# Attention scores by full-row matmuls of 512 columns, with the queries stored beside zeros, in place of pairs of half-row matmuls of 256 columns

## The chip, the cores and the metric

The kernel runs as one program on the 8 cores of one Trainium2 chip (two dies of four cores). The time is the device time of the slowest core, in microseconds (us). Each core takes one half of one latent sequence (1024 of its 2048 tokens) and two whole context sequences of 256 tokens; nothing is sent between cores. Engines are named as in the profile: PE (TensorE matmuls), PEld (TensorE weight loads), DVE (VectorE), ACT (ScalarE), POOL (GpSimd), SP (SyncE).

## The reference, cut to what matters

One layer: adaLN-modulated input `h`, projections of it, differential attention with 8 heads beside a retention branch, gates, an output projection and a LayerNorm. The part that the change touches is the attention:

```python
qa = qa.reshape(b, n, N_HEADS_A, 2, DK_A)      # DK_A = 64: two query/key halves m = 0, 1 per head
ka = ka.reshape(b, n, N_HEADS_A, 2, DK_A)
if ctx is not None:                            # latent tokens: rotary, and 256 cached context keys in front
    qa, ka_rot = _apply_rope(qa, cos, sin), _apply_rope(ka, cos, sin)
    k_all = concatenate([ctx_k, ka_rot], axis=1)
s = einsum('bqhmd,bkhmd->bmhqk', q, k) * DK_A ** -0.5     # scores of half m use only the 64 numbers of half m
p = softmax(s, axis=-1)
w = p[:, 0] - lam * p[:, 1]
out = einsum('bhqk,bkhd->bqhd', w, v)                     # DV_A = 128
```

The two halves of a head must not be mixed: the score of half 0 contracts over 64 numbers, that of half 1 over the other 64.

## The kernel before, in words

The program has stages that every engine runs in the same order, with a barrier between them (`meet`: an engine increments its own semaphore and waits for those of the other four):

- setup and LayerNorm (0 to about 201 us): `sp_ln`, `pool_ln`, `dve_ln`, `act_ln`, `pe_ln`. In `pool_ln` POOL waits for the last copy of the cached values (`cvb`), issues the weight load of head 1, sets three small pieces of SBUF to one, waits for them (L495) and goes to the barrier.
- attention (about 201 to 783 us): `pe_attn` and its siblings, described below.
- retention, and the gates and the output (to 1331 us). The change touches neither.

The attention of a core has 8 heads. Queries and keys stand in SBUF with the feature on the partition (partitions 0 to 63 hold half 0 and 64 to 127 half 1) and the token in the row: `qT` (1536 query tokens, 512 of them context) and `kT` (2560 key tokens), two buffers each, one for the head at work and one for the next. The 1536 queries are 6 groups `g` of 256. Groups 0 and 1 are the two context sequences and read 256 keys each; groups 2 to 5 are latent and read 2304 keys. A step (`gs`, 304 of them, 38 a head) takes 256 keys, as two blocks `j` of 128, against 256 queries:

- `scores` (L747): two blocks `j` times two halves `m`, four matmuls of 64 rows by 128 columns of weights (`kT`) and 256 moving columns (`qT`), into two PSUM banks, one for each `m`. Steps alternate between two such pairs of banks.
- ACT takes the exponential of both banks, 1024 columns, in one instruction (L832), into one of three buffers `E`.
- `products` (L763): eight matmuls with a block of `E` as weights and the 129 columns of `vS` (128 values and a one, which gives the softmax sum) moving, gathered in two PSUM banks over all steps of a group. At the end of a group DVE reads them out (`fin`, L929) before the first products of the next group may write.

PE's order is written out: products of step gs, scores of step gs + 2, then what `plan_attention` lists for that step in `PLAN2.post[gs]`. That list spreads the projections of the next head (16 units of 8 parts: 512-column matmuls at L742, or 128-column ones at L739) evenly over the steps of this head; a step gets about 3 parts, the last step of a group about 6. Head 7, the last, has no next head, so its steps hold only products, scores and the small transposes (`turn`, L783). The units of head 0 come ahead of all steps.

A unit of kind `qr` or `kr` is one that gets the rotary embedding (2 of queries and 4 of keys for each head): DVE shuffles it out of PSUM (L925) and multiplies it by the cosines (L926), POOL multiplies the shuffled copy by the sines (L991) and adds both into `qT` or `kT` (L997). The buffers `rs` and `r1` between them are double, so DVE waits for the add of two units earlier (L924). The context queries (unit `q`) need no rotation; DVE copies them (L901).

## Time and profile before

| | |
|---|---|
| median of 3 runs | 1329.77 us (1329.26 to 1332.37) |
| the profiled execution | 1332.14 us, span of its slowest core (core 1) 1331.1 us |
| spans of the 8 cores | 1313.5 to 1331.1 us, mean granted clock 0.904 to 0.913 |
| PE busy | 1052.3 us, 79% of the span, 9224 matmuls |
| DVE, ACT, POOL busy | 564.9, 570.1, 381.6 us |
| chain that ended last | PE 61%, DVE 10%, issue 8%, DMA 7%, ACT 6%, POOL 5% |
| L759, scores | 1216 matmuls (1088 on `kT`, 128 on `ckT`) |
| L778, products | 2432 matmuls |
| L832, exponential | 304 instructions of 1024 ns |

How to read it: times of rows are in us from the start of the span, all of the slowest core. A row of the timeline gives start, duration, engine, line, operation, output <- inputs, and how many instructions are merged into it; what stands in square brackets is how long the engine sat idle before it and whose end released it. The duration of one matmul includes the way through the array, so a burst of matmuls is best read from the starts of successive bursts. PEclk is TensorE's granted clock: 1.00 is 2.4 GHz and 0.50 is 1.2 GHz.

### The profile page before, as it was taken

How to read it: one execution, taken by the hardware profiler on the slowest of the kernel's cores; microseconds unless marked ns; L12 is line 12 of the kernel's file. 1: busy time of each engine (PE TensorE's matmuls, PEld its weight loads, DVE VectorE, ACT ScalarE, POOL GpSimd, SP SyncE). 2: the span in 40 equal slices, each digit the busy share in tenths (PEclk: the TensorE clock that was granted, in tenths of full speed). 3: DMA queues.
4: the chain of work that ended last, by engine and by line, in shares of the span. 5: the costliest groups of instructions: out<-in, count | busy, mean ns of one | idle time of the engine just before them, and what ended most of it. 6: DMA issues, size and time to landing. Idle time of an engine off the chain costs nothing.

```text
span 1331.1 us, 26254 instructions; the slowest of 8 cores (1313.5 to 1331.1 us)
## 1 busy us (share of the span) xinstructions
PE 1052.3 (79%) x9224; PEld 648.5 (49%) x9224; DVE 564.9 (42%) x1543; ACT 570.1 (43%) x827; POOL 381.6 (29%) x511
## 2 busy tenths in 40 slices
PE   1353338399999999999999779999999729999992
PEld 0033224156565656565656457666667514444441
DVE  0035524454545463636364323544444511123664
ACT  0024420456565656565655743445544521211211
POOL 3500004141515151505050100222121137622545
PEclk9655558699999999999999989999999959999997
DMA  7933332201101020202000301111110066666864
GB/s 142 131 75 110 95 142 49 32 10 22 29 16 34 11 40 10 38 13 33 17 2 17 49 1 29 29 25 29 29 30 5 9 147 159 91 94 111 143 152 149
DMA packets 55592, 78.25 MB, mean 59 GB/s; under 512 B 4004, under 2 KB 45734, under 8 KB 55078
## 3 DMA queue, kind: packets, MB, share of 16 engines
q0 software_dynamic: 40192, 37.75, 20.3%
q1 hardware_dynamic: 15272, 38.80, 8.7%
q8 instruction: 78, 1.28, 0.4%
q14 instruction: 50, 0.41, 0.1%
HBM read 102.76 MB, written 11.53 MB: 86 GB/s over the span
## 4 chain that ended last, share of the span: by engine, by line
PE 61%; DVE 10%; issue 8%; DMA 7%; ACT 6%; POOL 5%; SPq 1%; DVEq 0%; ACTq 0%; POOLq 0%
PE PS L1427 12%; PE PS L742 10%; PE PS L778 10%; PE PS L1139 7%; PE PS L759 6%; PE PS L739 4%; PE PS L1144 3%; DMA s_WG<-wg 2%; PE PS L1412 2%; ACT s_E L832 2%; DMA s_XT<-xs 2%; DMA s_wm<-w_mod 1%; DVE s_oa L939 1%; ACT s_XN L555 1%; DVE s_st L506 1%
## 5 line engine op out<-in xcount | busy, mean ns | idle before, releaser
L832 ACT ACTIVATE s_E<-PS 128x1024 bf16<-128x1024 f32 x304 | 308.6, 1024 | 180.9 <-PE PS L759 180.0
L778 PE MATMUL PS<-s_vS,s_E 128*128 128x129 bf16 x2176 | 169.8, 221 | 34.0 <-ACT s_E L832 28.2
L778 PEld LDWEIGHTS PS<-s_vS,s_E 128*128 128x128 bf16 x2176 | 141.2, 98 | 85.1 <-issue 51.1
L742 PE MATMUL PS<-s_hTa,s_WA 128*128 128x512 bf16 x576 | 159.4, 388 | 14.5 <-POOLq L362 12.3
L1019 POOL TENSOR_TENSOR s_ss<-s_ss,s_eps 128x2 f32<-128x2 f32 x48 | 10.1, 209 | 341.8 <-DVE s_o L943 341.8
L759 PE MATMUL PS<-s_qT,s_kT 64*128 64x256 bf16 x1088 | 107.3, 276 | 0.0
L1427 PE MATMUL PS<-s_hTa,s_WG 128*128 128x512 bf16 x384 | 88.6, 385 | 17.8 <-DMA s_WG<-wg 17.8
L1139 PE MATMUL PS<-s_WR,s_hTa 128*128 128x256 bf16 x768 | 94.6, 279 | 8.0 <-ACT s_qpl L1228 6.9
L585 PE MATMUL PS<-s_ident,s_XN 128*128 128x128 f32 x160 | 38.6, 424 | 58.4 <-ACT s_XN L555 58.4
L1139 PEld LDWEIGHTS PS<-s_WR,s_hTa 128*128 128x128 bf16 x768 | 73.6, 100 | 21.4 <-issue 9.2
L742 PEld LDWEIGHTS PS<-s_hTa,s_WA 128*128 128x128 bf16 x576 | 45.4, 99 | 75.6 <-issue 48.8
L991 POOL TENSOR_TENSOR s_rs<-s_rs,s_ropeS 128x512 f32<-128x512 f32 x48 | 60.9, 1269 | 43.6 <-DVE s_rs L925 43.5
L1427 PEld LDWEIGHTS PS<-s_hTa,s_WG 128*128 128x128 bf16 x384 | 37.8, 99 | 64.8 <-issue 21.5
L585 PEld LDWEIGHTS PS<-s_ident,s_XN 128*128 128x128 f32 x160 | 31.5, 223 | 66.6 <-issue 66.6
L1449 ACT ACTIVATE s_ta<-PS,s_bgTh 128x512 f32<-128x512 f32 x24 | 16.5, 687 | 103.5 <-PE PS L1427 103.5
L1488 DVE SCALAR_TENSOR_TENSOR s_ta<-s_ta,PS 128x512 f32<-128x512 f32 x24 | 16.5, 688 | 103.5 <-PE PS L1427 103.0
L424 PE MATMUL PS<-s_wm,s_silT 128*2 128x512 bf16 x48 | 19.7, 585 | 51.4 <-DVE s_silT L444 28.2
L1544 POOL TENSOR_TENSOR s_mT<-s_ta,s_tr 128x512 bf16<-128x512 f32 x24 | 30.2, 1259 | 86.4 <-DVE s_tr L1492 86.2
L1144 PE MATMUL PS<-s_hTa,s_WR 128*128 128x512 bf16 x192 | 45.0, 378 | 12.7 <-ACT s_onr L1243 12.1
L1277 DVE TENSOR_TENSOR s_kd<-PS,s_kdcol 128x256 bf16<-128x256 f32 x48 | 20.3, 422 | 81.3 <-PE PS L1139 81.3
L739 PE MATMUL PS<-s_WA,s_hTa 128*128 128x128 bf16 x768 | 53.0, 220 | 1.1 <-DVE s_tza L917 1.1
L1336 POOL COPY s_qk<-s_qk 128x256 bf16<-128x256 bf16 x24 | 9.5, 397 | 153.1 <-ACT s_qk L1218 153.1
(185 smaller groups left out, 1867.3 us busy)
## 6 DMA issues: line engine op xcount, KB each, us to landing
s_WG<-wg POOLq DMA_DIRECT2D x16, 1024.0 KB, 11.4
s_XT<-xs SPq DMA_DIRECT2D x20, 512.0 KB, 4.2
s_WA<-wa POOLq DMA_DIRECT2D x8, 1024.0 KB, 9.0
s_wm<-w_mod POOLq DMA_DIRECT2D x48, 128.0 KB, 7.4
s_WR<-wr POOLq DMA_DIRECT2D x8, 768.0 KB, 7.5
s_X<-xs SPq DMA_DIRECT2D x12, 512.0 KB, 6.6
y<-s_Z SPq DMA_DIRECT2D x12, 512.0 KB, 3.0
s_Z<-w_out SPq DMA_DIRECT2D x8, 512.0 KB, 9.8
```

The lines of the kernel that those rows point to most:

```text
L585: ins = pe.transpose(t.PS[:, kt, tt * 128:(tt + 1) * 128], t.XN[g % 3][:, kt * 128:(kt + 1) * 128], t.ident)
L739: ins = pe.matmul(PS[:, b, t4 * 128:(t4 + 1) * 128], lhsT=hcols(t, kt, tt * 128, 128), rhs=W[:, kt, c0:c0 + 128], start=(kt == 0), stop=(k ...
L742: ins = pe.matmul(PS[:, b, :], lhsT=W[:, x, c0:c0 + 128], rhs=hcols(t, x, a * 512, 512), start=(x == 0), stop=(x == 7))
L759: ins = pe.matmul(PS[:, (gs % 2) * 2 + m, j * 256:(j + 1) * 256], lhsT=kap[64 * m:64 * m + 64, :], rhs=t.qT[i][64 * m:64 * m + 64, q0:q0 + ...
L778: ins = pe.matmul(PS[:, 4 + qt, m * 256:m * 256 + 129], lhsT=E[:, m, j, qt * 128:(qt + 1) * 128], rhs=vap, start=(kp == 0 and j == 0 and m ...
L832: act.activation(out=t.E[gs % 3], in_=PS[:, b:b + 2, :].rearrange("p m (j q) -> p m j q", j=2), func=AF.Exp, scale=0.125).then_inc(s.ex, 1)
L991: pool.tensor_tensor(out=t.rs[ri % 2], in0=t.rs[ri % 2], in1=t.ropeS[:, (a - 1) * 512:a * 512], op=ALU.mult).then_inc(s.rope_m, 1)
L1139: ins = pe.matmul(PS[:, b, t2 * 256:t2 * 256 + 256 - c0], lhsT=hcols(t, kt, tt * 128, 128), rhs=t.WR[i][:, kt, c0:256], start=(kt == 0), s ...
L1144: ins = pe.matmul(PS[:, b, :], lhsT=t.WR[i][:, kt, 256:384], rhs=hcols(t, kt, a * 512, 512), start=(kt == 0), stop=(kt == 7))
L1412: ins = pe.matmul(PS[:, 6 + hf, :], lhsT=t.mT[:, kt, tt * 128:(tt + 1) * 128], rhs=W[:, kt, hf * 512:(hf + 1) * 512], start=(kt == 0), sto ...
L1427: ins = pe.matmul(PS[:, u % NB4, :], lhsT=W[:, kt, q * 128:(q + 1) * 128], rhs=src[:, kt, tg * 512:(tg + 1) * 512], start=(kt == 0), stop= ...
L1544: pool.tensor_tensor(out=t.mT[:, j, tg * 512:(tg + 1) * 512], in0=t.ta[n % 2], in1=t.tr[n % 2], op=ALU.add).then_inc(s.g_m, 1)
```

## The change

The query buffer gets another form. `qz` holds, for each of the 6 groups, two blocks of 256 columns: in block `m` only the 64 partitions of half `m` hold queries, the other 64 partitions hold zeros. One matmul with all 128 rows of a key block as weights and the 512 columns of a group moving then gives the scores of both halves, since the zeros take out the other half. A step has two such matmuls (one for each block `j`, each into one whole PSUM bank) where it had four. `E` is laid out as `[j, m, query]` where it was `[m, j, query]`. The zeros are written once, by four POOL memsets of 64 partitions by 6 x 256 elements ahead of the first barrier, each waiting for the one before. What was written to `qT` by one instruction is written to `qz` by two, one for each half: DVE's copy of unit `q`, and POOL's add for `qr` units, with a wait for each of the two. The semaphore `rope_add` now counts two for each unit.

```diff
-    t.qT = [p2.alloc(f"qT{i}", [128, NQ_TOK], BF16) for i in range(2)]
+    t.qz = [p2.alloc(f"qz{i}", [128, 6, 2, 256], BF16) for i in range(2)]
...
-    pool.wait_ge(s.memset, 8)
+    for i in range(2):
+        pool.wait_ge(s.memset, 8 + 2 * i)
+        pool.memset(t.qz[i][0:64, :, 1, :], 0.0).then_inc(s.memset, 1)
+        pool.wait_ge(s.memset, 9 + 2 * i)
+        pool.memset(t.qz[i][64:128, :, 0, :], 0.0).then_inc(s.memset, 1)
+    pool.wait_ge(s.memset, 12)
     meet(pool, s, 1, "pool")
...
-            for m in range(2):
-                ins = pe.matmul(PS[:, (gs % 2) * 2 + m, j * 256:(j + 1) * 256], lhsT=kap[64 * m:64 * m + 64, :],
-                                rhs=t.qT[i][64 * m:64 * m + 64, q0:q0 + 256], start=True, stop=True)
+            ins = pe.matmul(PS[:, (gs % 2) * 2 + j, :], lhsT=kap, rhs=t.qz[i][:, g, :, :], start=True, stop=True)
...
-                                    lhsT=E[:, m, j, qt * 128:(qt + 1) * 128], rhs=vap,
+                                    lhsT=E[:, j, m, qt * 128:(qt + 1) * 128], rhs=vap,
...
         if kind == "q":
-            dve.tensor_copy(out=t.qT[i][:, 0:512], in_=PS[:, b, :]).then_inc(s.u_dve, 1)
+            for m in range(2):
+                ins = dve.tensor_copy(out=t.qz[i][64 * m:64 * m + 64, 0:2, m, :],
+                                      in_=PS[64 * m:64 * m + 64, b, :].rearrange("p (g q) -> p g q", g=2))
+            ins.then_inc(s.u_dve, 1)
...
             if ri >= 2:
-                dve.wait_ge(s.rope_add, ri - 1)
+                dve.wait_ge(s.rope_add, 2 * (ri - 1))
...
-        dst = (t.qT if kind == "qr" else t.kT)[i][:, a * 512:(a + 1) * 512]
-        pool.tensor_tensor(out=dst, in0=t.r1[ri % 2], in1=t.rs[ri % 2], op=ALU.add).then_inc(s.rope_add, 1)
+        if kind == "kr":
+            pool.tensor_tensor(out=t.kT[i][:, a * 512:(a + 1) * 512], in0=t.r1[ri % 2], in1=t.rs[ri % 2], op=ALU.add).then_inc(s.rope_add, 2)
+            return
+        for m in range(2):
+            rows = slice(64 * m, 64 * m + 64)
+            pool.tensor_tensor(out=t.qz[i][rows, 2 * a:2 * a + 2, m, :],
+                               in0=t.r1[ri % 2][rows, :].rearrange("p (g q) -> p g q", g=2),
+                               in1=t.rs[ri % 2][rows, :].rearrange("p (g q) -> p g q", g=2), op=ALU.add).then_inc(s.rope_add, 1)
+            pool.wait_ge(s.rope_add, 2 * ri + 1 + m)
```

POOL, from the end of the LayerNorm stage over the barrier into the first rotary units of head 0, before (`cvb` and `vS` are the pieces set to one, `rs` and `r_0`, `r_1` the buffers of the rotary units):

```order
17 L492 MEMSET s_cvb_93 128x16
18 L494 MEMSET s_vS_78_120 128x20
19 L494 MEMSET s_vS_79_121 128x20
20 L991 TENSOR_TENSOR s_rs_85_127<-s_rs_85_127,s_ropeS_99 128x512
21 L997 TENSOR_TENSOR s_kT_76_118<-s_r_0_83_125,s_rs_85_127 128x512
22 L991 TENSOR_TENSOR s_rs_86_128<-s_rs_86_128,s_ropeS_99 128x512
23 L997 TENSOR_TENSOR s_qT_74_116<-s_r_1_84_126,s_rs_86_128 128x512
24 L991 TENSOR_TENSOR s_rs_85_127<-s_rs_85_127,s_ropeS_99 128x512
```

The same place of the changed kernel:

```order
17 L492 MEMSET s_cvb_93 128x16
18 L494 MEMSET s_vS_78_120 128x20
19 L494 MEMSET s_vS_79_121 128x20
20 L497 MEMSET s_qz_74_116 64x6x256
21 L499 MEMSET s_qz_74_116 64x6x256
22 L497 MEMSET s_qz_75_117 64x6x256
23 L499 MEMSET s_qz_75_117 64x6x256
24 L996 TENSOR_TENSOR s_rs_85_127<-s_rs_85_127,s_ropeS_99 128x512
25 L1002 TENSOR_TENSOR s_kT_76_118<-s_r_0_83_125,s_rs_85_127 128x512
26 L996 TENSOR_TENSOR s_rs_86_128<-s_rs_86_128,s_ropeS_99 128x512
27 L1006 TENSOR_TENSOR s_qz_74_116<-s_r_1_84_126,s_rs_86_128 64x2x256 x2
28 L996 TENSOR_TENSOR s_rs_85_127<-s_rs_85_127,s_ropeS_99 128x512
```

Four memsets stand between the old ones and the barrier, and the add of a query unit is there twice, ahead of the next unit's multiply. The barrier itself is no row; it lies ahead of the first multiply (L991, L996).

PE in the steps of head 0, before (`vS` and `E` are the products, `qT` and `kT` or `ckT` the scores, `WA` the projections of head 1, `on` a transpose):

```order
60 L742 MATMUL PS<-s_hTb_44,s_WA_52_94 128x512 x3
61 L778 MATMUL PS<-s_vS_78_120,s_E_81_123 128x129 x8
62 L759 MATMUL PS<-s_qT_74_116,s_kT_76_118 128x256 x4
63 L742 MATMUL PS<-s_hTb_44,s_WA_52_94 128x512
64 L788 MATMUL PS<-s_identb_49,s_on_104_146 128x128 x2
```

And in the changed kernel:

```order
60 L747 MATMUL PS<-s_hTb_44,s_WA_52_94 128x512 x3
61 L780 MATMUL PS<-s_vS_78_120,s_E_81_123 128x129 x8
62 L762 MATMUL PS<-s_qz_74_116,s_kT_76_118 128x512 x2
63 L747 MATMUL PS<-s_hTb_44,s_WA_52_94 128x512
64 L790 MATMUL PS<-s_identb_49,s_on_104_146 128x128 x2
```

The steps keep their order and their place; four matmuls of 256 columns have become two of 512.

## Rows read from the trace of the kernel before

**Rows 1.** Busy time by stage: us, then each engine, PEclk, DMA share, GB/s.
```profile
0.00:201.60 201.60, 71.08 (x248) 43.84 (x248) 59.78 (x159) 50.33 (x72) 28.34 (x62) 0.61 0.53 115
257.90:729.10 471.20, 445.18 (x4993) 275.42 (x4993) 237.40 (x701) 278.83 (x285) 147.87 (x171) 1.00 0.10 21
729.10:782.80 53.70, 39.99 (x470) 24.71 (x469) 17.39 (x74) 38.98 (x40) 7.31 (x14) 0.94 0.21 31
```

**Rows 2.** Timeline of PE in one step of head 5 (643.4 to 645.2 us).
```profile
643.48 0.62 PE L778 MATMUL PS<-s_vS,s_E 128*128 128x129 bf16 x8
644.03 0.39 PE L759 MATMUL PS<-s_qT,s_kT 64*128 64x256 bf16 x4
644.36 0.84 PE L739 MATMUL PS<-s_WA,s_hTa 128*128 128x128 bf16 x12
645.04 0.33 PE L778 MATMUL PS<-s_vS,s_E 128*128 128x129 bf16 x3
```

**Rows 3.** Timeline of PE, 643.9 to 644.12 us: the first two score matmuls alone.
```profile
644.03 0.28 PE L759 MATMUL PS<-s_qT,s_kT 64*128 64x256 bf16 x2
```

**Rows 4.** Timeline of PE and DVE, 215.9 to 221 us: 512-column bursts, and the copy of `q`.
```profile
217.39 0.73 DVE L925 STREAM_SHUFFLE s_rs<-PS 128x512 f32<-128x512 f32 x1
218.61 0.68 DVE L901 CAST s_qT<-PS 128x512 bf16<-128x512 f32 x1
218.84 1.89 PE L742 MATMUL PS<-s_hTa,s_WA 128*128 128x512 bf16 x8 [0.75 <-DVE s_r L926]
220.83 0.69 DVE L905 COPY s_stage_k<-PS 128x512 f32<-128x512 f32 x1 [1.54 <-PE PS L742]
```

**Rows 5.** Groups by line and shape: busy us, mean ns | idle before, releaser.
```profile
L778 PE MATMUL PS<-s_vS,s_E 128*128 128x129 bf16 x2176 | 169.8, 221 | 34.0 <-ACT s_E L832 28.2 <-DVE s_oa L939 4.4 <-issue 0.9
L742 PE MATMUL PS<-s_hTa,s_WA 128*128 128x512 bf16 x576 | 159.4, 388 | 14.5 <-POOLq L362 12.3 <-DVE s_r L926 2.2
```

**Rows 6.** Timeline of all engines around the first barrier, 190 to 202 us.
```profile
198.70 0.69 DVE L535 CAST s_cvb<-s_cst 128x1024 bf16<-128x1024 f32 x1 [4.68 <-DMA s_cst<-cv]
199.95 0.89 POOL L385 DMA_DIRECT2D s_WA<-wa  x1 [139.93 <-DVE s_cvb L535]
200.86 0.32 POOL L494 MEMSET s_vS<- 128x20 bf16 x2
201.63 7.66 PE L742 MATMUL PS<-s_hTa,s_WA 128*128 128x512 bf16 x24 [12.30 <-POOLq L362]
```

**Rows 7.** Groups of POOL over the whole program: memsets, and a copy.
```profile
L1336 POOL COPY s_qk<-s_qk 128x256 bf16<-128x256 bf16 x24 | 9.5, 397 | 153.1 <-ACT s_qk L1218 153.1
L1319 POOL MEMSET s_stB<- 64x256 bf16 x1 | 0.3, 305 | 2.1 <-DVEq L362 2.1
L390 POOL MEMSET s_kfar<- 128x128 f32 x1 | 0.2, 204 | 0.4 <-POOLq L1576 0.4
L392 POOL MEMSET s_one_col<- 128x1 f32 x1 | 0.1, 95 | 0.0
```

**Rows 8.** Timeline of POOL in the first rotary units of head 0.
```profile
209.30 1.27 POOL L991 TENSOR_TENSOR s_rs<-s_rs,s_ropeS 128x512 f32<-128x512 f32 x1
210.71 1.27 POOL L997 TENSOR_TENSOR s_qT<-s_r,s_rs 128x512 bf16<-128x512 f32 x1
211.94 1.27 POOL L991 TENSOR_TENSOR s_rs<-s_rs,s_ropeS 128x512 f32<-128x512 f32 x1
```

**Rows 9.** Timeline of POOL and DVE in head 5, units of head 6.
```profile
608.77 1.27 POOL L997 TENSOR_TENSOR s_qT<-s_r,s_rs 128x512 bf16<-128x512 f32 x1
614.75 0.73 DVE L925 STREAM_SHUFFLE s_rs<-PS 128x512 f32<-128x512 f32 x1
```

**Rows 10.** Timeline of PE and ACT in head 7, 743.9 to 746.6 us.
```profile
742.98 2.02 ACT L832 ACTIVATE s_E<-PS 128x1024 bf16<-128x1024 f32 x2 [0.24 <-PE PS L759]
744.14 0.62 PE L778 MATMUL PS<-s_vS,s_E 128*128 128x129 bf16 x8 [0.33 <-ACT s_E L832]
744.69 0.39 PE L759 MATMUL PS<-s_qT,s_kT 64*128 64x256 bf16 x4
745.24 2.02 ACT L832 ACTIVATE s_E<-PS 128x1024 bf16<-128x1024 f32 x2 [0.24 <-PE PS L759]
```

**Rows 11.** Busy time of two stretches of head 7 with the lower clock.
```profile
749.10:752.50 3.40, 3.40 (x31) 2.18 (x29) 0.48 (x2) 1.46 (x2) 0.89 (x2) 0.50 0.00 0
773.00:776.40 3.40, 3.38 (x28) 2.19 (x29) 0.76 (x4) 1.17 (x2) 0.89 (x2) 0.50 0.03 7
```

More of the change, by code:

```diff
@@ L748, in scores @@
         i = h % 2
-        q0 = g * 256
         if g == 0:
@@ L752, in scores @@
         if g == 2 and kp == 0:
-            pe.wait_ge(s.rope_add, 6 * (h + 1))
+            pe.wait_ge(s.rope_add, 12 * (h + 1))
         if gs >= 2:
@@ L831, in act_attn @@
         b = (gs % 2) * 2
-        act.activation(out=t.E[gs % 3], in_=PS[:, b:b + 2, :].rearrange("p m (j q) -> p m j q", j=2),
+        act.activation(out=t.E[gs % 3], in_=PS[:, b:b + 2, :].rearrange("p j (m q) -> p j m q", m=2),
                        func=AF.Exp, scale=0.125).then_inc(s.ex, 1)
@@ L1022, in pool_attn @@
     pool.wait_ge(s.rstd, 48)
-    pool.wait_ge(s.rope_add, 48)
+    pool.wait_ge(s.rope_add, 96)
     meet(pool, s, 2, "pool")
```

## The prediction

> **What bounds the kernel now.** I read the busy time by stage first. In heads 0 to 6 of the attention PE is busy 445 of 471 us at full clock [rows 1]: its own stream of matmuls sets the pace, and what a step costs is what the starts of successive bursts are apart. In head 7 there are no projections; PE is busy 40 of 54 us, ACT 39. The LayerNorm stage is bound by neither: PE is busy 71 of 202 us, and what ends it is a barrier.
>
> Second, the timeline of PE in a plain step of head 5 [rows 2]. Products start at 643.48, scores at 644.03, projections at 644.36, the next products at 645.04: 0.55 + 0.33 + 0.68 = 1.56 us with no idle time. Some of it is neither column nor wait. Eight products in a burst are busy 0.62 us, one alone takes 0.221 [rows 5], so they start (0.62 - 0.221)/7 = 0.057 apart and eight need 0.456; the scores start only after 0.55, 0.09 later. The twelve projections need 0.68/12 = 0.057 each and the products behind them start at once, so a change of operands alone costs no gap. The first two score matmuls, one for each half of the rows, both lie within 0.28 us [rows 3], and four within 0.39: the halves run side by side, the second pair 0.11 behind the first. So 1024 score columns pass in the time of 512, 0.21 us, and the remaining 0.33 - 0.21 = 0.12 us are lost before the next full-row matmul. Side by side wins 0.21 a step, and the two changes between half rows and full rows lose 0.09 + 0.12 = 0.21.
>
> Third, the barrier at 201 us [rows 6]. DVE's last copy starts at 198.70; POOL then issues a load and sets three small pieces, and PE, idle for 12.3 us, starts at 201.63, released by POOL. Whatever POOL does there is on the path.
>
> Fourth, head 7 [rows 10]. Two exponentials take 2.02 us and the pair recurs after 745.24 - 742.98 = 2.26 us, with ACT waiting for the scores and PE for the exponential: a round trip of two steps through exponential, products and scores.
>
> **The change part by part.**
>
> PE, heads 0 to 6, 266 steps. Removed: 4 score matmuls and both gaps. Added: 2 full-row matmuls of 512 columns. Bursts of that shape take (1.89 - 0.388)/7 = 0.215 us each [rows 4, 5], so products and scores would need 0.456 + 2 x 0.215 = 0.886 us where they need 0.88 now. The difference, 0.006, is below the 0.01 of the rows; I take 0 us in all. With each of the starts off by its rounding, the bounds are 0.02 a step either way, -5 and +5 us. The number of waits at ends of groups does not change: the products of a new group wait for DVE's read-out, which starts from the last products as before, and PE has the same amount of work in between.
>
> The Trainium skill (TensorEngine Tiling (Array Packing), Overview, Theoretical Speedup) gives up to twice the speed for a contraction of 64 rows or fewer, which speaks against this change: by that alone giving it up would cost 0.21 x 266 = 56 us. The same page (Tiling Modes, Key Properties) says that a change of tiling mode drains the array. The trace shows both, and in a step this short they cancel.
>
> Head 7. The round trip gets longer, though PE's work does not. From the products' start to the end of the scores it is now 0.55 + 0.39 = 0.94 us [rows 10]; with full rows 0.456 + 0.215 + 0.388 = 1.06, since the second matmul of 512 columns ends later than four of 256 that run in pairs. That is 0.11 to 0.12 us for each two steps, and 36 of the 38 steps are of this kind: 18 x 0.11 = +2.0 us. If ACT had slack that hides it the term would be 0; ACT waits 0.24 us in each pair, so it has not.
>
> POOL, zeros before the barrier. Four memsets of 64 partitions by 1536 elements, one after the other. No memset of this size is in the trace. Those that are took 95 ns for 1 element a partition, 204 for 128, and 305 for 256 on 64 partitions in bf16 [rows 7], so neither the type nor the number of partitions matters much and an element costs (305 - 95)/255 = 0.82 ns. 1536 of them: 1.36 us. A POOL instruction that waits for the one before starts 1.41 us after a start that lasts 1.27, 0.14 more [rows 8]. So 4 x (1.36 + 0.14) = +6.0 us, all on the path, since everything behind the barrier moves with it. Bounds: 4 x (0.305 + 0.14) = 1.8 us if a larger memset cost no more than the largest seen; 4 x (1.91 + 0.14) = 8.2 at the rate of the copy, (397 - 95)/255 = 1.18 ns an element. I take the memset's rate, the same operation.
>
> POOL, two adds for each query unit. The columns stay 512, and by the memset rows half the partitions does not mean half the time: I take 1.27 us for each. In the first units of head 0 POOL works without a pause (209.30, 210.71, 211.94), and PE's unit at 218.84 waits for DVE, which waits for the adds [rows 4, 8]. The second add of the first query unit starts 1.41 behind the first, and the next multiply 1.41 behind that instead of 1.23: +1.6 us on the path (bounds: 0.9 if half the partitions halve an add, 1.8). The second query unit is the last rotary unit of the head; nobody waits for it before the latent groups. In later heads the add at 608.77 would be over by about 611.5 and the shuffle that needs the buffer comes at 614.75 [rows 9]: 3 us of cover, 0 us. If that cover were gone, 1.6 us for each of 14 units.
>
> DVE, two copies of `q` where there was one: +0.6 us for each head, behind which DVE idles 1.54 us before the next unit [rows 4]: 0 us. The exponential reads the same 1024 columns; the order inside `E` costs nothing, as both forms read whole columns of two banks.
>
> Sum: 0 + 2.0 + 6.0 + 1.6 = +9.6 us. Against the profiled execution, 1332.1 us (span 1331.1), that makes 1341.7. The median of the runs shown is 2.4 us below that execution, 1329.8, so the forecast for the time is 1339.4, 0.7% slower.
>
> **The rivals.**
>
> 1. The gaps stay and the pairs are gone. If the 0.09 and 0.12 us belonged to the scores as such (their wait, their banks) and not to the change of rows, a step would grow by 0.21 us, 266 x 0.21 = 56, with the rest 1395 us. Against it: projections follow scores with no wait of their own and still lose the 0.12, while products follow projections across a wait with no gap [rows 2].
>
> 2. The clock stays up in head 7. Twice the granted clock falls to 0.50 there for 3.4 us each, after the waits at the end of a group, with PE busy throughout [rows 11]. Fuller scores mean more array time in each step. Work of 3.4 us at half clock takes 1.7 at full: -3.4 us if both go, 1336. It can as well fall once more than now: +1.7.
>
> 3. The zeros are cheap, at the lower bound: 1.8 instead of 6.0 us, 1335.2. With the short add and a kept clock too it comes to 1331, within the noise.
>
> 4. The other side, faster. A full-row score matmul may start sooner behind its neighbour than the 0.215 us of the projections, its weights being loaded ahead while the products run. In the limit, 512 full-row columns in the 0.107 us that the pairs show now, a step would save 0.21 us: 56 - 9.6, so 1283. It decides the sign from 9.6/266 = 0.036 us a step, a start-to-start of 0.197 us. Against it: eight projections with a new weight block each, and nothing to wait for, hold 0.215 [rows 4]. The Trainium skill (TensorE: Matmul & The Clock Gate, Back-to-back issue gap) gives about 131 ns as the sustained spacing of 512-column matmuls with their weight loads, and 216 for an isolated one; by the first figure, as an estimate, the scores would save 0.17 us a step. This trace agrees with the second.
>
> **How the numbers follow.** Forecast 0.79; rival 1 0.04; rival 2 0.05; rival 3 0.08; rival 4 0.04. The time is that of the forecast, 1339.4. The range: down, the cheap zeros give 1335 and 2 us more for the clock or for PE's rounding, 1333; up, the copy's rate (+2.2) and half of PE's bound with one more fall of the clock, 1346. Outside are rivals 1 and 4 and the corners, under 0.2. About 0.3%, 4 us, is what a measurement of this kernel can tell from no change. Slower by more: the forecast with its upper and middle part, rivals 1 and 2 and most of 3, 0.87. Within: the corner of cheap zeros and a kept clock, 0.09. Faster: rival 4, 0.04.
>
> **What would show it.** In the profile after: the products' first start to the next burst behind the scores 0.88 to 0.89 us in a plain step, score starts 0.215 apart and no 0.09 ahead of them; four memset rows of about 1.36 us, and PE starting near 207.6 instead of 201.6; a first exponential 7.6 us later than before; heads 0 to 6 as long as before; head 7 longer by 2 us, its pair at 2.37. The forecast is wrong if a memset lasts under 0.9 us, if heads 0 to 6 differ by more than 0.7 us each, or if the adds on 64 partitions take half as long.

## The result, and the profile after

The changed kernel takes 1339.99 us (median of 7 runs, 1335.11 to 1342.1) where the kernel before takes 1331.0 (7 runs in the same comparison, lowest 1328.79). The ratio is 1.0059 with a 95% interval of 1.0041 to 1.0077: slower by 7.8 us, between 5.5 and 10.2. The forecast was 1339.4 us, 9.6 us slower.

In some runs one die's clock is lower and the time 40 to 140 us longer; every ratio in this document leaves them out, while the medians count them.

The page of the changed kernel, from the slowest of its cores (core 2), with the lines that answer to those of before. Columns as before: busy us, share of the span, instructions; then groups with count, busy us, mean ns, idle before and releaser.

```profile
span 1338.2 us, 24986 instructions; the slowest of 8 cores (1325.0 to 1338.2 us)
PE 1050.1 (78%) x8500; PEld 670.3 (50%) x8616; DVE 570.4 (43%) x1551; ACT 569.6 (43%) x827; POOL 406.8 (30%) x531
L834 ACT ACTIVATE s_E<-PS 128x1024 bf16<-128x1024 f32 x304 | 308.2, 1023 | 184.2 <-PE PS L762 184.0
L762 PE MATMUL PS<-s_qz,s_kT 128*128 128x512 bf16 x475 | 147.5, 381 | 3.8 <-issue 0.2
```

(475 of the 544 score matmuls on `kT` have a record; of all 8616 matmuls 116 are missing.) PE's busy time is nearly the same as before, 1050.1 against 1052.3 us, although the row of the scores has grown from 107.3 to 147.5 us. Busy time cannot say where the 7.8 us are. The starts in the traces can. The span of each core, cut at the same events in both kernels, mean over the 8 cores of one profiled execution each, in us:

| stretch | before | after | difference | forecast |
|---|---|---|---|---|
| start to DVE's last copy of cached values | 192.5 | 190.8 | -1.7 | 0 |
| that copy to PE's first projection (the barrier) | 3.0 | 9.0 | +6.0 | +6.0 |
| to the third tanh (the first units of head 0) | 34.5 | 36.1 | +1.6 | +1.6 |
| to the first exponential | 20.5 | 20.5 | 0.0 | 0 |
| heads 0 to 6 | 472.9 | 473.2 | +0.3 | 0 |
| head 7, first to last exponential | 53.1 | 53.45 | +0.4 | +2.0 |
| the rest (retention, gates, output) | 547.0 | 550.1 | +3.1 | 0 |

The five stretches in the middle, with the parts that the forecast names, give +8.3 us. The first stretch ends with DVE's wait for a transfer (3.81 us in the first row below, 4.68 in [rows 6]). In the last, PE's wait for `wg` was longer (17.9 us in the mean of the cores instead of 15.3), and so was the time at the lower clock (66.6 us instead of 62.9). Over the eleven kernels that were profiled for this document the rest has means between 546.4 and 550.1 us, and single cores run from 541 to 556. Whether the change has a part in it is taken up with the third experiment.

**The barrier.** Timeline of the changed kernel, core 2, all engines, against [rows 6]:

```profile
189.87 0.69 DVE L540 CAST s_cvb<-s_cst 128x1024 bf16<-128x1024 f32 x1 [3.81 <-DMA s_cst<-cv]
191.12 0.89 POOL L385 DMA_DIRECT2D s_WA<-wa  x1 [133.57 <-DVE s_cvb L540]
192.47 1.37 POOL L497 MEMSET s_qz<- 64x1536 bf16 x1
193.96 1.37 POOL L499 MEMSET s_qz<- 64x1536 bf16 x1
195.45 1.37 POOL L497 MEMSET s_qz<- 64x1536 bf16 x1
196.94 1.37 POOL L499 MEMSET s_qz<- 64x1536 bf16 x1
199.14 7.10 PE L747 MATMUL PS<-s_hTa,s_WA 128*128 128x512 bf16 x23 [17.54 <-POOLq L362]
```

Four memsets of 1.37 us, 1.49 apart, stand between the load's issue and the barrier, and PE's idle time ahead of its first projection has grown from 12.30 to 17.54 us, with the same releaser.

**The first rotary units.** POOL and DVE of the same core, against [rows 8]:

```profile
206.43 1.28 POOL L996 TENSOR_TENSOR s_rs<-s_rs,s_ropeS 128x512 f32<-128x512 f32 x1
207.85 2.67 POOL L1006 TENSOR_TENSOR s_qz<-s_r,s_rs 64x512 bf16<-64x512 f32 x2
210.63 0.01 DVE L930 LOAD_MASK_SELECT s_rs<-PS  x1 [2.72 <-POOL s_qz L1006]
210.72 1.27 POOL L996 TENSOR_TENSOR s_rs<-s_rs,s_ropeS 128x512 f32<-128x512 f32 x1 [0.20 <-POOL s_qz L1006]
```

From the add's start to the next multiply it was 211.94 - 210.71 = 1.23 us; now it is 210.72 - 207.85 = 2.87. Two adds on 64 partitions are busy 2.67 us, so one takes as long as one on 128. DVE waits 2.72 us for the adds where it had waited 1.22 to 1.31 for one.

**A plain step.** PE of core 2, against [rows 2]:

```profile
642.84 0.62 PE L780 MATMUL PS<-s_vS,s_E 128*128 128x129 bf16 x8
643.29 0.59 PE L762 MATMUL PS<-s_qz,s_kT 128*128 128x512 bf16 x2
643.73 0.83 PE L744 MATMUL PS<-s_WA,s_hTa 128*128 128x128 bf16 x12
644.40 0.62 PE L780 MATMUL PS<-s_vS,s_E 128*128 128x129 bf16 x8
```

Products 0.45, scores 0.44, projections 0.67: 1.56 us, as before. The products lost the gap behind them (0.55 became 0.45) and the scores grew by as much (0.33 became 0.44). In the median of the 49 steps of this form, the same on every core to 2 ns, 0.551 + 0.325 + 0.680 us became 0.455 + 0.432 + 0.670.

**Head 7.** ACT and PE of core 5, against [rows 10]:

```profile
745.35 2.02 ACT L834 ACTIVATE s_E<-PS 128x1024 bf16<-128x1024 f32 x2 [0.34 <-PE PS L762]
746.52 0.61 PE L780 MATMUL PS<-s_vS,s_E 128*128 128x129 bf16 x8 [0.32 <-ACT s_E L834]
746.97 0.59 PE L762 MATMUL PS<-s_qz,s_kT 128*128 128x512 bf16 x2
747.71 2.02 ACT L834 ACTIVATE s_E<-PS 128x1024 bf16<-128x1024 f32 x2 [0.34 <-PE PS L762]
```

The pair of exponentials recurs after 2.36 us instead of 2.26, and ACT's wait in it has grown from 0.24 to 0.34. Yet head 7 as a whole is only 0.4 us longer.

### The profile page after: what moved, and what is told of

Read it like the earlier page. It is cut to its first block, busy times and chain, and to the rows that moved or that the text cites. A ratio compares the mean times of both kernels' runs of the same rounds, so it can differ in the third digit from the quotient of the medians.

```text
span 1338.2 us, 24986 instructions; the slowest of 8 cores (1325.0 to 1338.2 us)
## 1 busy us (share of the span) xinstructions
PE 1050.1 (78%) x8500; PEld 670.3 (50%) x8616; DVE 570.4 (43%) x1551; ACT 569.6 (43%) x827; POOL 406.8 (30%) x531
## 4 chain that ended last, share of the span: by engine, by line
PE 60%; DVE 10%; issue 8%; DMA 7%; ACT 7%; POOL 5%; SPq 1%; DVEq 0%; ACTq 0%; POOLq 0%
PE PS L1439 12%; PE PS L780 10%; PE PS L747 9%; PE PS L762 7%; PE PS L1151 7%; PE PS L744 4%; PE PS L1156 3%; DMA s_WG<-wg 3%; PE PS L1424 2%; ACT s_E L834 2%; DMA s_wm<-w_mod 2%; DMA s_XT<-xs 2%; ACT s_XN L560 1%; DVE s_oa L944 1%; POOL s_Z L1538 1%
## 5 line engine op out<-in xcount | busy, mean ns | idle before, releaser
L747 PE MATMUL PS<-s_hTa,s_WA 128*128 128x512 bf16 x565 | 156.6, 388 | 20.3 <-POOLq L362 17.5
L762 PE MATMUL PS<-s_qz,s_kT 128*128 128x512 bf16 x475 | 147.5, 381 | 3.8 <-issue 0.2
L747 PEld LDWEIGHTS PS<-s_hTa,s_WA 128*128 128x128 bf16 x576 | 56.1, 100 | 84.6 <-issue 28.1
L996 POOL TENSOR_TENSOR s_rs<-s_rs,s_ropeS 128x512 f32<-128x512 f32 x48 | 61.0, 1270 | 34.6 <-DVE s_rs L930 32.8
L744 PEld LDWEIGHTS PS<-s_WA,s_hTa 128*128 128x128 bf16 x768 | 47.7, 98 | 15.0 <-issue 1.7
```

Of the source, the lines that this page charges most:

```text
L744: ins = pe.matmul(PS[:, b, t4 * 128:(t4 + 1) * 128], lhsT=hcols(t, kt, tt * 128, 128), rhs=W[:, kt, c0:c0 + 128], start=(kt == 0), stop=(k ...
L747: ins = pe.matmul(PS[:, b, :], lhsT=W[:, x, c0:c0 + 128], rhs=hcols(t, x, a * 512, 512), start=(x == 0), stop=(x == 7))
L762: ins = pe.matmul(PS[:, (gs % 2) * 2 + j, :], lhsT=kap, rhs=t.qz[i][:, g, :, :], start=True, stop=True)
L996: pool.tensor_tensor(out=t.rs[ri % 2], in0=t.rs[ri % 2], in1=t.ropeS[:, (a - 1) * 512:a * 512], op=ALU.mult).then_inc(s.rope_m, 1)
```

## The experiments

The theory: the loss is the zeros (6.0 us) and the second add of one query unit (1.6 us), both outside the step loop; inside it the two matmul forms cost the same, because what the pairs win side by side (0.21 us a step) is lost again at the two changes between half and full rows. The rivals: that the matmul form itself carries the loss; that the 3 us behind the attention belong to the change; that the gaps belong to the scores and not to the change of rows.

### The zeros ahead of the last copy

```diff
+    pool.wait_ge(s.x_tr, 20)
+    for i in range(2):
+        pool.wait_ge(s.memset, 5 + 2 * i)
+        pool.memset(t.qz[i][0:64, :, 1, :], 0.0).then_inc(s.memset, 1)
+        pool.wait_ge(s.memset, 6 + 2 * i)
+        pool.memset(t.qz[i][64:128, :, 0, :], 0.0).then_inc(s.memset, 1)
+    pool.wait_ge(s.memset, 9)
     pool.wait_ge(s.cvb, 2)
     load_wa(nc, d, t, s, 1)
...
-    (the four memsets and their waits in front of the barrier)
```

The wait is for the last transpose of the LayerNorm stage, whose buffers lie where `qz` is.

> The changed kernel with its four zero memsets moved from behind the last cached-value copy (on the way to the barrier) to ahead of the wait for it, where POOL has nothing else to do. Theory (the loss is mostly the zeros on the way to the barrier): the stretch from DVE's last copy to PE's first projection falls from 9.0 us to 3.0 us, as before the change, and the time from about 1339 to 1333 us, a ratio of 1.002 to the kernel before. What is left is the second add (1.6 us) and the round trip of head 7. Rival (the zeros lie beside a load or another wait, and the 3 us by which the stretch after the attention was longer in the changed kernel's profile are a part of the change): the time stays above 1336 us and the stretch after the last exponential stays at 550 us where it was 547 before.

Measured: 1330.97 us (12 runs) against 1328.69, ratio 1.0015 (1.0006 to 1.0024), +2.0 us. The copy-to-projection stretch is 3.1 us, the first units 36.2, the rest 549.5. POOL of core 2:

```profile
170.64 1.37 POOL L493 MEMSET s_qz<- 64x1536 bf16 x1 [114.15 <-PE PS L592]
175.11 1.37 POOL L495 MEMSET s_qz<- 64x1536 bf16 x1
190.90 0.89 POOL L385 DMA_DIRECT2D s_WA<-wa  x1 [14.42 <-DVE s_cvb L542]
```

The memsets are over 14 us before POOL is needed. From +7.8 to +2.0 us: the zeros were 6 us of the loss. The rival fails on the time. The rest stays near 549 us here too, as the rival has it: see the third experiment.

### The query units last

```diff
-HEAD_UNITS = (("kr", 1), ("qr", 1), ("kr", 2), ("kr", 3), ("kr", 4), ("qr", 2), ("q", 0), ("k", 0), ("v", 0),
+HEAD_UNITS = (("kr", 1), ("kr", 2), ("kr", 3), ("kr", 4), ("qr", 1), ("qr", 2), ("q", 0), ("k", 0), ("v", 0),
```

on top of the early zeros.

> As the run with the early zeros, and the six rotary units of each head in another order: the four key units first, the two query units last, so that in head 0 nobody waits for a query unit's second add. Theory: PE's first projection to the third tanh of head 0 goes from 36.1 us back to 34.5 us, the time to about 1331.5 us, a ratio of 1.000 to 1.001. Rival (the second adds cost something in every head, by POOL holding up DVE): the first stretch gains 1.6 us, but the other order shifts the wait to another place and the time stays at that of the run with early zeros alone.

Measured: 1329.17 us (12 runs), ratio 0.9994 (0.9981 to 1.0008). The first units take 34.4 us where they took 36.2, heads 0 to 6 473.35 where they took 473.5. POOL of core 7 in head 0: the pair of adds now has nobody behind it that PE waits for.

```profile
211.59 1.27 POOL L998 TENSOR_TENSOR s_rs<-s_rs,s_ropeS 128x512 f32<-128x512 f32 x1
213.01 2.67 POOL L1008 TENSOR_TENSOR s_qz<-s_r,s_rs 64x512 bf16<-64x512 f32 x2
215.88 1.27 POOL L998 TENSOR_TENSOR s_rs<-s_rs,s_ropeS 128x512 f32<-128x512 f32 x1 [0.20 <-POOL s_qz L1008]
```

With zeros and second add hidden, the full-row kernel is as fast as the kernel before (-2.5 to +1.1 us).

### Only the matmul form undone

```diff
-            ins = pe.matmul(PS[:, (gs % 2) * 2 + j, :], lhsT=kap, rhs=t.qz[i][:, g, :, :], start=True, stop=True)
+            for m in range(2):
+                ins = pe.matmul(PS[:, (gs % 2) * 2 + m, j * 256:(j + 1) * 256], lhsT=kap[64 * m:64 * m + 64, :],
+                                rhs=t.qz[i][64 * m:64 * m + 64, g, m, :], start=True, stop=True)
```

and `E` in the layout of before.

> The changed kernel with only PE's part undone: four half-row matmuls of 256 columns for each step again, reading the halves out of the buffer with zeros; zeros, double copy and double adds stay. Theory (PE's form costs nothing in heads 0 to 6): heads 0 to 6 take 472.9 us where they took 473.2, the round trip of two steps in head 7 is 2.265 us again instead of 2.367, and the clock falls at least twice in head 7 on most cores, as in the kernel before, so that head 7 is no shorter than the 53.1 us of before; the time is 1338 to 1339 us, a ratio of 1.006, the same as that of the full change within the noise. Rival (the matmul form carries the loss): the time falls to 1331 us. Rival on the clock (that it stayed up in head 7 on three cores by a shift in time and not by the fuller matmuls): head 7 has no fall on some cores here too and takes 51.5 us there.

Measured: 1336.87 us (6 runs) against 1328.69, ratio 1.0060 (1.0044 to 1.0076), the same as with full rows (1.0059). Heads 0 to 6: 473.28 us, against 473.24 with full rows. PE of core 3 in a plain step:

```profile
643.39 0.62 PE L782 MATMUL PS<-s_vS,s_E 128*128 128x129 bf16 x8
643.94 0.39 PE L763 MATMUL PS<-s_qz,s_kT 64*128 64x256 bf16 x4
644.26 0.84 PE L744 MATMUL PS<-s_WA,s_hTa 128*128 128x128 bf16 x12
```

0.55 and 0.32 us, as before the change. So the matmul form is worth nothing there, and the 0.3 us by which both lie above the 472.9 of before come with the new buffer or with what writes it. Head 7: 52.7 us, against 53.45 with full rows and 53.1 before, 0.4 less than the theory's least; the pair recurs after 2.266 us, and the clock fell in it on all 8 cores.

The rest is 547.0 us here, with the zeros, the adds and the larger buffer all in place, so these did not make it 3 us longer. The run does not clear the matmul form, which is undone in it. In the traces, one execution of each kernel, the rest takes 546.4 to 547.9 us with half rows (five kernels) and 547.8 to 550.1 with full rows (six). The run times speak against a cost of that size: over the runs that the ratios count, the mean span of the eight cores is 1320.8 us for the full-row kernel of the run before this one against 1321.7 for the kernel before, and 1315.7 against 1317.5 us for the two kernels with the freed barrier further below, full rows first. Why the rest differs in the traces stays open.

### Full rows, 256 columns

```diff
-            ins = pe.matmul(PS[:, (gs % 2) * 2 + j, :], lhsT=kap, rhs=t.qz[i][:, g, :, :], start=True, stop=True)
+            ins = pe.matmul(PS[:, (gs % 2) * 2 + j, 0:256], lhsT=kap, rhs=t.qz[i][:, g, 0, :], start=True, stop=True)
```

> The changed kernel with full-row score matmuls of 256 columns instead of 512: the scores of the second half are left out (the exponential reads old numbers in their place). It has two matmuls of 256 columns for each step, so as many array columns as the pairs side by side of the kernel before, and no change between half and full rows. Theory (0.21 us of each step before were gaps of the change of rows): score starts 0.107 us apart, no gap ahead of or behind them, products and scores 0.456 + 0.214 = 0.67 us where they were 0.88, heads 0 to 6 shorter by up to 266 x 0.21 = 56 us, less what the exponential (1.0 us a step) and DVE's read-outs at group ends give back. Rival (the gaps belong to the scores, for their wait or their banks): products and scores still take 0.88 us and the heads last as long as before.

Measured: 1296.15 us (one run). PE of core 3:

```profile
604.71 0.62 PE L780 MATMUL PS<-s_vS,s_E 128*128 128x129 bf16 x8
605.16 0.38 PE L762 MATMUL PS<-s_qz,s_kT 128*128 128x256 bf16 x2
605.38 0.28 PE L790 MATMUL PS<-s_identb,s_on 128*128 128x128 bf16 x2
```

The kernel leaves out the scores of half 1, and the exponential reads old numbers in their place. Products 0.45, scores 0.22: 0.67 us, where the four half-row matmuls, which run in two pairs and so take the same number of columns' time, need 0.88 [rows 2]. The difference of 0.21 us is the two gaps, and they go with the change of rows, not with the scores. A plain step of projections of 512 columns goes from 1.534 us (head 3 of before) to 1.321. Heads 0 to 6 take 434.4 us, 38.5 less and not 56. PE's waits for DVE's read-out of a group say where most of the other part went (engine, line, releaser, us in all, times, longest; first the changed kernel, core 5, 260 to 731 us):

```profile
PE PS L780 <- DVE s_oa L944: 11.7, 21, 0.9
```

and with 256 columns, 260 to 693 us:

```profile
PE PS L780 <- DVE s_oa L944: 24.0, 40, 1.2
```

The read-out takes as long as ever and PE arrives earlier: 12.3 us of the missing 17.5. PE's waits ahead of the transposes (L790 <- DVE L931) grew too, from 8.2 to 13.8 us in the same windows.

### The four score matmuls in another order

```diff
-        for j in range(2):
-            kap, _ = keys2(t, h, g, kp, j)
-            for m in range(2):
+        for m in range(2):
+            for j in range(2):
+                kap, _ = keys2(t, h, g, kp, j)
```

in the kernel before.

> The kernel before, with the four half-row score matmuls of a step in another order: both key blocks of half 0, then both of half 1, instead of the two halves of one block next to each other. Theory (the halves run side by side only where neighbours in the stream use different rows): only the middle two of the four can overlap, so from the first score start to the last it is 0.21 us instead of 0.12, a plain step is 1.64 us instead of 1.53 to 1.56, and heads 0 to 6 are about 0.107 x 266 = 28 us longer (501 us). Rival (the array works through the rows of both halves as a whole and the order is of no account): the step and the time stay as before.

The theory was wrong: 1334.1 us in the one of its two runs that counts; the other took 1392.0. PE of core 5:

```profile
644.58 0.40 PE L759 MATMUL PS<-s_qT,s_kT 64*128 64x256 bf16 x4
644.91 0.84 PE L739 MATMUL PS<-s_WA,s_hTb 128*128 128x128 bf16 x12
645.59 0.62 PE L778 MATMUL PS<-s_vS,s_E 128*128 128x129 bf16 x8
```

0.33 us from the scores to the projections, as in [rows 2]; the plain step is 1.537 us against 1.534, heads 0 to 6 473.7 us against 472.9. The step is 3 ns longer, and 266 of them make the 0.8 us. Two matmuls still start within a few ns of each other (the four at 644.579, 644.586, 644.699 and 644.706 in the trace; 3 ns apart in the kernel before), although the first two in the program use the same rows. Either the array can take a matmul of one half ahead of one of the other, or small matmuls overlap whatever their rows. The next run tells which.

### One half, four times

```diff
-                ins = pe.matmul(PS[:, (gs % 2) * 2 + m, j * 256:(j + 1) * 256], lhsT=kap[64 * m:64 * m + 64, :],
-                                rhs=t.qT[i][64 * m:64 * m + 64, q0:q0 + 256], start=True, stop=True)
+                ins = pe.matmul(PS[:, (gs % 2) * 2 + m, j * 256:(j + 1) * 256], lhsT=kap[0:64, :],
+                                rhs=t.qT[i][0:64, q0:q0 + 256], start=True, stop=True)
```

> The kernel before, with all four half-row score matmuls of a step on the rows of half 0 (the scores of half 1 are left out and those of half 0 computed twice). Theory (the side-by-side running comes from the halves using different rows, and the gaps from the change between half and full rows): the four go one behind the other, first to last start 3 x 0.107 = 0.32 us instead of 0.12, the gaps of 0.09 ahead and 0.09 behind stay, a plain step is 0.21 us longer (1.74 instead of 1.53) and heads 0 to 6 are about 0.21 x 266 = 56 us longer, 529 us. Rival (small matmuls of any rows overlap, or the array takes each half-row matmul at half its columns): the step stays at 1.53 us and heads 0 to 6 at 473 us. Since the order of the four made no difference in the other run, this one also tells whether that was because the array sorts them by rows.

Measured: 1393.04 us (one run). PE of core 3:

```profile
690.20 0.62 PE L778 MATMUL PS<-s_vS,s_E 128*128 128x129 bf16 x8
690.75 0.61 PE L759 MATMUL PS<-s_qT,s_kT 64*128 64x256 bf16 x4
691.29 0.82 PE L742 MATMUL PS<-s_hTa,s_WA 128*128 128x512 bf16 x3
```

Products to scores 0.55 as before, scores to projections 0.54 instead of 0.33: the four now start 0.11 apart (690.754, .874, .983, 691.093), the gap ahead is there, and a plain step is 1.748 us, 0.214 longer. So the halves run side by side because they use different rows; the PSUM banks are those of before. With the run before it: if two on one half start 0.11 apart, each pair there that starts 7 ns apart is one of each half, and the first matmul of half 1 started ahead of the second of half 0, which stands before it in the program. The rows do not name the half of a matmul, so this is a conclusion and not a reading. Heads 0 to 6 take 516.0 us, 43 more and not 56. The other 13 us came out of PE's waits: for DVE's read-out from 11.9 to 5.4 us, for the exponential, the transposes' input and the issue from 13.9 to 8.1 together (core 1 of before, core 3 here), the reverse of the run with 256 columns.

The run had a second effect that none of the theories foresaw. Head 7 took 74.8 us in the mean instead of 53.1. Busy time of head 7 and the beginning of what follows, core 3:

```profile
257.90:769.00 511.10, 496.00 (x4984) 323.51 (x4985) 235.46 (x696) 277.93 (x285) 146.93 (x171) 1.00 0.09 19
772.00:845.00 73.00, 69.25 (x431) 43.14 (x429) 12.84 (x53) 35.64 (x35) 4.27 (x10) 0.50 0.17 23
```

The granted clock fell to 0.50 between 5 and 8 us into head 7. It stayed there for 82 to 85 us on five cores; on the other three it came up once, after 7 to 10 us, and fell again for 44. With full rows the columns of a step's scores hold PE as long as here (0.43 us at full clock), and there the clock is up for most of head 7.

### Zeros of four bytes

```diff
-        pool.memset(t.qz[i][0:64, :, 1, :], 0.0).then_inc(s.memset, 1)
+        pool.memset(t.qz[i][0:64, :, 1, :].bitcast(F32), 0.0).then_inc(s.memset, 1)
```

and the same for the other half.

> The changed kernel with the same zeros written as 768 elements of four bytes for each memset instead of 1536 of two. Theory (a memset costs 0.82 ns an element, whatever its size): each memset takes 0.73 us instead of 1.37, DVE's last copy to PE's first projection 6.4 us instead of 9.0, the time 2.6 us below that of the changed kernel. Rival (POOL is bound by bytes): 1.37 us each, 9.0 us.

Measured: 1335.27 us (one run, too few to compare times). The rows of core 7 answer the question:

```profile
196.91 0.73 POOL L497 MEMSET s_qz<- 64x768 f32 x1
197.75 0.73 POOL L499 MEMSET s_qz<- 64x768 f32 x1
```

0.73 us each, and the copy-to-projection stretch 6.4 us. The memset's time goes by elements, not by bytes: (1.37 - 0.73)/768 = 0.83 ns each.

### The barrier off PE's way, in both forms

The kernel before, with PE's first two units of head 0 ahead of its barrier, and POOL's load of head 1's weights behind it:

```diff
-    pool.wait_ge(s.cvb, 2)
-    load_wa(nc, d, t, s, 1)
+    pool.wait_ge(s.x_tr, 20)
     pool.memset(t.cvb[:, :, :, 128:129], 1.0).then_inc(s.memset, 1)
...
     pool.wait_ge(s.memset, 8)
+    pool.wait_ge(s.cvb, 2)
     meet(pool, s, 1, "pool")
+    load_wa(nc, d, t, s, 1)
...
-    pe.drain()
-    meet(pe, s, 1, "pe")
...
+    for n, (h, kind, a) in enumerate(PLAN2.first):
+        if n == 2:
+            meet(pe, s, 1, "pe")
```

> The kernel before with the barrier at 201 us taken off PE's way: PE does the first two units of head 0 ahead of it, in the idle time that it spends waiting for the cached values, and POOL issues the weight load of head 1 behind the barrier and sets its pieces to one ahead of the last copy. Theory: the rotary chain of DVE and POOL, which PE waits for in the first units, starts at the barrier instead of 4 us behind PE's start; DVE's last copy to DVE's first shuffle falls from 7.1 us to about 1, and everything behind moves 6 us ahead: 1324 us, a ratio of 0.9955. Rival (the load of head 1's weights, now later, is late for step 0 of head 0, or the idle time only moves to the end of the first units): no gain.

> The changed kernel with its two costs taken off the path (zeros early, query units last) and the same freed barrier as in the other run. Theory (the two matmul forms cost the same once the zeros and second adds are hidden, up to 0.7 us in head 7): the same time as the kernel before with the freed barrier within 0.15%, a ratio of 0.996 to the kernel before. Rival (one of the forms is better by more than the noise when nothing else differs): the two differ by more than 3 us, and their plain steps by 0.01 us.

Measured: the half-row kernel 1325.05 us (12 runs), ratio 0.9969 (0.9947 to 0.9991); the full-row kernel, with early zeros and query units last, 1324.18 us (6 runs), ratio 0.9949 (0.9935 to 0.9962), both against 1330.5 us. From DVE's last copy to the third tanh it is 32.2 and 32.3 us where it was 37.5, so 5.3 us are won in both. Full-row kernel, core 7, around the barrier:

```profile
183.93 5.23 PE L747 MATMUL PS<-s_hTa,s_WA 128*128 128x512 bf16 x16
192.55 0.69 DVE L542 CAST s_cvb<-s_cst 128x1024 bf16<-128x1024 f32 x1 [3.87 <-DMA s_cst<-cv]
194.25 0.73 DVE L932 STREAM_SHUFFLE s_rs<-PS 128x512 f32<-128x512 f32 x1
195.70 6.14 PE L747 MATMUL PS<-s_hTb,s_WA 128*128 128x512 bf16 x16 [6.54 <-DVE s_r L933]
```

DVE's first shuffle starts 1.7 us behind the last copy where it took 7.1. Both forms beat both kernels of the comparison, and their two intervals overlap: which form is better cannot be told from the times.

## Why the prediction was right, and where it was not

**The barrier, +6.0 us: right.** Each memset was put at 1.36 us from smaller ones and lasts 1.37; the stretch grew by 6.0. The run with early zeros took the time back to +2.0 us.

**The second add, +1.6 us: right.** The stretch of the first units grew by 1.6 us and came back with the query units last. That an add on half the partitions takes as long as one on all was argued from memset rows and is what the rows of the adds show. The lower bound of 0.9 us was worked out too high: two adds of half the length would take 2 x (0.64 + 0.14) = 1.56 us instead of 1.23, +0.3. Nothing hangs on it, as the adds did not get shorter. DVE's two copies of `q` take 1.39 us where one took 0.68, and the stretch to the first exponential did not grow.

In the later heads the second adds and copies were put at nothing, with 3 us of cover up to a shuffle. That was the wrong neighbour: POOL's own next multiply comes sooner. Changed kernel, core 2, head 5:

```profile
608.10 2.67 POOL L1006 TENSOR_TENSOR s_qz<-s_r,s_rs 64x512 bf16<-64x512 f32 x2
610.98 1.26 POOL L996 TENSOR_TENSOR s_rs<-s_rs,s_ropeS 128x512 f32<-128x512 f32 x1 [0.20 <-POOL s_qz L1006]
```

From the multiply ahead of the add to the one behind it are 4.29 us, where they were 3.78. Heads 0 to 6 were 0.4 to 0.6 us longer in five of the kernels with the new buffer and 0.35 in the changed one, with either form of matmul. That the delay of the adds makes this is not shown: with the query units last it stayed at 0.5.

**The plain step, 0: right,** and for the reason given. The rows say 0.45 + 0.44 where the sum said 0.456 + 0.430; the projections behind are 0.010 us shorter, which the sum did not have. That the gaps belong to the change of rows was an argument from one row; the run with 256 columns of full rows shows it (0.67 against 0.88 us), and the one with the matmul form undone shows that nothing is left over (473.28 against 473.24 us). Rival 1 (gaps that stay, 1395 us) and rival 4 (full-row matmuls closer than 0.215 us, 1283) are excluded by the same rows.

**Head 7, +2.0 us: mis-sized.** Measured: +0.4 us in the mean. Two things were wrong in that term: the count of the steps, and that the clock was taken as unchanged. The round trip did grow, by 2.367 - 2.266 = 0.10 us for two steps, but not 18 times: at the start of each of the four groups the steps wait for DVE's read-out, and the intervals between their exponentials (2.51 and 0.92 us) are the same in both kernels. Four of the nine intervals in a group grow by 0.10, 16 in all, so this part is 1.6 us. And rival 2, to which 0.05 was given as a case by itself, came true in part beside the forecast: the clock fell less. Head 7's length against the time at the lower clock in it, over the 8 cores of each kernel (worked out from the clock records and the starts of the exponentials):

| kernels | time at 0.50 in head 7, mean by kernel | cores with none | head 7 without a fall (line through the cores; with half rows extended to 0) | for each 3.4 us of fall |
|---|---|---|---|---|
| half rows: before, form undone, other order, barrier freed | 9.0, 8.5, 9.4, 7.7 us | 0 of 32 | 50.7 to 51.3 us | +0.7 to +0.9 |
| full rows: changed, early zeros, queries last, four bytes, barrier freed | 3.8, 4.7, 5.1, 5.5, 3.4 us | 11 of 40 | 52.2 to 52.3 us | +1.0 |

So, as an estimate from these lines, the longer round trip costs about 1.4 us (0.9 to 1.6 by the kernels taken; the intervals say 1.6) and the steadier clock gives about 1.1 back. Full rows of 256 columns, which hold PE half as long, had 7.3 us at 0.50 and a fall on all 8 cores. That the form and not a shift in time keeps the clock up is borne out by the run with the form undone: it has the zeros' shift, and the falls are back on all 8 cores. Two stretches of head 7, each of one core (columns as in [rows 1]); first the changed kernel, core 5:

```profile
731.30:784.60 53.30, 39.58 (x396) 23.73 (x395) 17.31 (x74) 38.57 (x40) 7.30 (x14) 1.00 0.23 31
```

and with the form undone, core 4:

```profile
731.30:784.00 52.70, 38.60 (x465) 24.21 (x465) 17.08 (x72) 37.75 (x38) 7.33 (x14) 0.94 0.23 31
```

PE's busy time is nearly the same and the granted clock is 1.00 in the one and 0.94 in the other. Busy time does not tell the two apart.

**The range and the sum.** 1340.0 us lies near the forecast of 1339.4. The closeness is helped by chance: the terms made 9.6 us, the stretches of the change measure 8.3, and the ratio says 7.8 with an interval of 5.5 to 10.2; the kernel before took 1331.0 us in this comparison, 1.2 more than the median that the forecast started from.

**The rule of the Trainium skill** that was weighed, up to twice the speed for a contraction of 64 rows or fewer (TensorEngine Tiling (Array Packing), Overview, Theoretical Speedup), is true of the matmuls here: with one half four times the scores' first start to the next burst went from 0.33 to 0.54 us. The rule that stands beside it on the same page (Tiling Modes, Key Properties), that a change of tiling mode drains the array, decides what it is worth: two changes cost 0.21 us, as much as 1024 columns side by side win. And of the two spacings for 512 columns (TensorE: Matmul & The Clock Gate, Back-to-back issue gap), 131 and 216 ns, this kernel shows the second, 216 ns from start to start both in its projections and in its new scores.

## What to carry to other kernels

A burst of half-row matmuls among full-row ones saves columns and pays for two changes between half and full rows, here 0.21 us; read the starts on either side of the burst before you count the columns, since PE's busy row does not show the gaps. One-time work of a few microseconds can weigh more than a change in the loop, if it stands on the way to a barrier (6.0 us here, against nothing in the loop): put it behind the last wait that its buffer needs, not in front of the barrier. When a step is a round trip between engines, the length of the last matmul counts and not PE's total (here 0.10 us for each pair of steps in head 7).

## What the runs showed of the hardware that was not expected

- The order of half-row matmuls in a burst hardly mattered. Four of them in the order half 0, half 0, half 1, half 1 ran in the same 0.33 us as in alternation, in two pairs starting 7 ns apart; four on one half took 0.54. From this it follows that a matmul of one half can start ahead of an earlier one of the other.
- PE's busy time alone does not tell what the granted clock does. The columns of four matmuls of one half in each step of head 7 held PE as long as those of two full-row ones, and the clock fell to 0.50 within 9 us and stayed there to the end of the head on five of eight cores. Two halves side by side: 7.7 to 9.4 us at 0.50 in head 7. Full rows, half of whose numbers are zeros: 3.4 to 5.5 us. What differs between the first and the last is the rows in use, and with them the gaps and the length of a step. No run varied the numbers themselves, so whether zeros count as work for the clock is known only as far as this.
- A POOL memset takes 0.83 ns for each further element of two bytes and of four (1.37 us for 1536, 0.73 for 768), and a POOL add on 64 partitions takes as long as one on 128 (2.67 us for two).
